# A hybrid GLA/SGU and MoE layer on one core: expert 0's seventh and eighth weight piece in places of their own

## The chip, the core and the metric

The kernel runs on one core of a Trainium2 chip. The core has five engines that each work through a queue of their own: TensorE (matrix products, with its weight loads as a second row in the profile), VectorE, ScalarE, GpSimd (called POOL in the profile) and SyncE (SP), which here only issues transfers. Sixteen transfer engines, shared by all queues, move data between the device memory and the core's on-chip memory. The metric is the device time of one execution in microseconds; lower is better.

## What is computed

One layer over 512 sample tokens and 128 prompt tokens of width 1024, all in fp32. A mixer (gated linear attention and a spatial gating unit) is followed by a mixture of experts in which each of 16 experts chooses its tokens, 64 of the sample and 16 of the prompt:

```python
def ec_moe(x, router_w, w1, w3, w2):
    ...
    probs = jax.nn.softmax(jnp.matmul(xf.astype(jnp.float32), router_w.astype(jnp.float32)), axis=-1)
    cap = EC_CAPACITY_FACTOR * N // N_EXPERTS
    gates, idx = lax.top_k(probs.T, cap)
    xe = xf[idx]
    h = jax.nn.silu(jnp.einsum('ecd,edf->ecf', xe, w1)) * jnp.einsum('ecd,edf->ecf', xe, w3)
    ye = jnp.einsum('ecf,efd->ecd', h, w2) * gates[..., None].astype(x.dtype)
    out = jnp.zeros_like(xf).at[idx.reshape(-1)].add(ye.reshape(-1, D))
    return out.reshape(b, T, D)

def trunk_layer(...):
    ...
    x = x + gate1 * jnp.matmul(jnp.concatenate([o, s], axis=-1), w_out)
    h2 = rmsnorm(x, norm2_w) * (1.0 + scale2) + shift2
    x = x + gate2 * ec_moe(h2, router_w, w1, w3, w2)
```

A final RMSNorm gives the outputs. Each expert has 3 x 2048 x 1024 fp32 weights, 24 MB.

## The kernel before

The trunk (mixer, routing) takes about the first 333 us, the sixteen experts the rest. All weights come through a ring of six slots of 2 MB in on-chip memory (`ring`, 4096 fp32 values in each of 128 partitions per slot). In the trunk three of the slots (0 to 2) hold weights and the other three hold queries, keys, values and gates. An expert's weights are twelve pieces of one slot each: numbers m = 0 to 7 are the up weights (w1 and w3 in turn, two of eight slices of the inner dimension each), 8 to 11 the down weights. The text calls them piece 1 to piece 12, so piece n is m = n - 1. Piece m of any expert goes to slot `EXPERT_SLOT[m % RING]`, slots 3, 4, 5, 2, 0, 1 in this order, and since twelve is twice six the order is the same for every expert.

SyncE issues the loads in program order (`load_expert_chunk`, line 587, the transfer itself line 596), each after a wait that its slot has been read (`wait_trunk_chunk_read` for what the trunk left in the slot, `wait_expert_chunk_read` for the piece six back). TensorE waits for a piece in `wait_expert_chunk` by a count on the slot's semaphore. Expert 0's first three pieces go as soon as the mixer's outputs are done (line 626 and on), the fourth when the last conditioning weights have been read, the fifth and sixth when the two halves of the output weights have been read; the fifth waits also for `gathered` (line 628), the landing of the row fetch below. The seventh and all later pieces wait for the piece six back.

The rows themselves: the residual rows `x` are saved to device memory by GpSimd, tile by tile of 128 tokens (`save_rows`, line 695, counted in `acc_saved`), as are the normed rows `xn2`, which lie in `feat` (line 697, `xn2_saved`). Tiles 0 to 3 are sample tokens, tile 4 the prompt. When the sample's routing is known (`slotsS`, the places of each expert's tokens), GpSimd fetches expert 0's 64 sample rows from the saved normed rows with an indirect transfer (line 730, `gathered`); TensorE turns them (line 1236) and begins expert 0's products. The prompt's rows are routed and fetched a little later (line 736), while expert 0 is under way. For later experts three indirect transfers (`gather`, line 701) fetch the rows one expert ahead, and after each expert its results are added to the saved residual rows (line 749).

On TensorE the up products are line 1273, the down products lines 1289 (sample) and 1300 (prompt); every fp32 product stands as two records in the trace, so an expert has 384 + 128 + 64 = 576 records. Expert 0 is special: over its first five pieces TensorE does two of three parts of the slots first (32 records a piece), with routing work of the prompt between them, then the third part of these five (16 records each), then piece 6 (48 records) and pieces 7 and 8 (the first 32 of their 96 records read piece 7, the next 32 piece 8). Experts 1 to 14 run in a hardware loop, and the last is written out again: between its pieces 9 and 10 SyncE loads the finished residual rows (five of 512 KB, line 641) for the outputs of all rows that the last expert doesn't touch.

Of the kernel before, what the change touches and what calls it, by code (L numbers as in the profile page):

```python
# [25 lines left out]
D = 1024  # L26
KT = D // P
SAMPLE, PROMPT = 512, 128
TILES = (SAMPLE + PROMPT) // P
ST = SAMPLE // P  # L30
# [14 lines left out]
LAST = EXPERTS - 1  # L45
# [6 lines left out]
CHUNK_F = 4096  # L52
RING = 6
# [95 lines left out]
JOB, TRUNK_IN_BANK = job_numbers()  # L149
# [28 lines left out]
CHUNK_SLOT = [slot for c, slot in TRUNK_CHUNKS]  # L178
# [11 lines left out]


EXPERT_SLOT = [3, 4, 5, 2, 0, 1]
LOADS_BEFORE = [CHUNK_SLOT.count(s) for s in range(RING)]
EXPERT_LOADS = 12

def trunk_kernel(nc, x_prompt, x_sample, s0_f, s0_b, c, c_ctx, ada_w, ada_b, norm1_w, w_in, wa2_f, ba_f,
                 wa2_b, ba_b, gla_norm_w, sgu_norm_w, sgu_ws, sgu_bs, w_out, norm2_w, router_w, w1, w3, w2,
                 final_norm_w, table, pos_row, pos_col, y_prompt, y_sample, new_f, new_b):
    with ExitStack() as ctx:
        def sb(name, cols):  # L200
            return ctx.enter_context(nc.sbuf_tensor(name, [P, cols], F32))

        def sem(name):
            return ctx.enter_context(nc.semaphore(name))
# [19 lines left out]
        router_amp = sb("router_amp", 2 * KT * EXPERTS)[:].rearrange("p (k w e) -> p k w e", w=2, e=EXPERTS)  # L224
        group_sum = sb("group_sum", PART)[:]
        fold = sb("fold", P)[:]
        x = sb("x", TILES * D)[:].rearrange("p (t d) -> p t d", t=TILES)
        feat = sb("feat", TILES * D)
        hT = feat[:].rearrange("p (k n) -> p k n", k=KT)
        xn2 = feat[:].rearrange("p (t d) -> p t d", t=TILES)  # L230
# [116 lines left out]
        psum_filled = [sem(f"psum_filled{b}") for b in range(BANKS)]  # L347
        psum_stored = [sem(f"psum_stored{b}") for b in range(BANKS)]
        slot_loaded = [sem(f"slot_loaded{s}") for s in range(RING)]
        extra_loaded = {name: sem(f"extra_loaded_{name}") for name in EXTRA}  # L350
        qk_pair_loaded = [sem(f"qk_pair_loaded{c}") for c in range(PAIRS - 1)]
        ada_shift_loaded = [sem(f"ada_shift_loaded{c}") for c in range(PAIRS)]
# [150 lines left out]
        def chunk(slot):  # L503
            return ring[:, slot * CHUNK_F:(slot + 1) * CHUNK_F]
# [6 lines left out]
            pe.wait_ge(slot_loaded[slot], 16 * loads_up_to(n))  # L511
            return chunk(slot).rearrange("p (k n) -> p k n", k=KT)

        def wait_expert_chunk(pe, m, expert):
            slot = EXPERT_SLOT[m % RING]
            pe.wait_ge(slot_loaded[slot], 16 * (LOADS_BEFORE[slot] + m // RING + 1) + expert * (16 * EXPERT_LOADS // RING))
            return chunk(slot)

        def wait_trunk_chunk_read(sp, n):
# [46 lines left out]
        def _(sp):  # L566
# [7 lines left out]
            for c, (piece, loaded) in enumerate(first_pieces):  # L574
# [12 lines left out]
            def load_expert_chunk(m, expert):  # L587
                slot = EXPERT_SLOT[m % RING]
                if m < 8:
                    which, k2 = EXPERT_CHUNKS[m]  # L590
                    src = (w1, w3)[which][0, bass.ds(expert, 1)].rearrange("a (p k) n -> p (a k) n", p=P)[:, 2 * k2:2 * k2 + 2, :]
                    dst = chunk(slot).rearrange("p (k n) -> p k n", k=2)
                else:
                    src = w2[0, bass.ds(expert, 1)].rearrange("a (p k) n -> p (a k) n", p=P)[:, (m - 8) * 4:(m - 8) * 4 + 4, :]
                    dst = chunk(slot).rearrange("p (k n) -> p k n", k=4)
                sp.dma_start(dst, src).then_inc(slot_loaded[slot], 16)


            for n, ((name, col), slot) in enumerate(TRUNK_CHUNKS):
# [21 lines left out]

            wait_filled(sp, JOB["o", TILES - 1])
            sp.wait_ge(o_ready, TILES)
            for m in range(RING):
                if m >= 3:
                    wait_trunk_chunk_read(sp, chunk_before(EXPERT_SLOT[m], len(TRUNK_CHUNKS)))
                if m == 4:
                    sp.wait_ge(gathered, 16)
                load_expert_chunk(m, 0)
            for m in range(RING, EXPERT_LOADS):  # L630
                wait_expert_chunk_read(sp, m - RING, 0)
                load_expert_chunk(m, 0)
            with sp.Fori(1, LAST) as expert:
                for m in range(EXPERT_LOADS):
                    wait_expert_chunk_read(sp, m - RING, expert)
                    load_expert_chunk(m, expert)
# [20 lines left out]
        def _(pool):  # L657
# [68 lines left out]
            wait_filled(pool, JOB["o", ST])  # L726
            nc.gpsimd.memset(xe[:, :, SLOTS:PADDED], 0.0).then_inc(xe_zeroed, 1)
            pool.wait_ge(xn2_saved, 16 * ST)
            wait_stored(pool, JOB["slotsS",])
            pool.indirect_dma_start(out=xe_rows[0:CAP_S, :], out_offset=None, in_=xn2_dram[0:SAMPLE, :],  # L730
                                    in_offset=bass.IndirectOffsetOnAxis(ap=slot_first_s[0:CAP_S, 0:1], axis=0)).then_inc(gathered, 16)
# [42 lines left out]
        def _(pe):  # L774
# [490 lines left out]
            def expert_products(expert, first=False, last=False):  # L1265
# [11 lines left out]
                    return mm  # L1277

                def up_chunk(which, k2):
                    return wait_expert_chunk(pe, EXPERT_CHUNKS.index((which, k2)), expert).rearrange("p (k n) -> p k n", k=2)  # L1280

                def down_sample(i, w):

# [18 lines left out]
                    return mm  # L1302

                def down_chunk(i):
                    return wait_expert_chunk(pe, 8 + i, expert).rearrange("p (k n) -> p k n", k=4)

                if not first:
                    pe.wait_ge(xe_ready, expert)
# [978 lines left out]
```

## Time and profile before

| | us |
|---|---|
| median of 3 runs | 1336.98 (1335.88 to 1337.0) |
| the profiled execution | 1337.34 |
| its span in the profile | 1335.5 |
| TensorE's matmuls busy | 1319.6 (99%) |
| TensorE's weight loads busy | 469.9 (35%) |
| VectorE busy | 462.4 (35%) |

The span is the time between the first and the last instruction; what lies around it is 1.84 us. A busy TensorE means that a matmul was under way, so what matters is where it waits and for whom. The chain is followed back from the last instruction, from each step to what released it. For a transfer the time from its issue to its landing counts its queueing too. The profile shows the granted clock of TensorE as a share of its full 2.4 GHz; 0.5 is its other level, 1.2 GHz.

### The profile page before, as it was taken

To read this page: it belongs to the slowest core of one execution; us is meant where nothing else is said; L and a number is where in the kernel's file an instruction comes from. 1 tells how busy PE (TensorE), PEld (TensorE's weight loads), DVE (VectorE), ACT (ScalarE), POOL (GpSimd) and SP (SyncE) were. 2 spreads that over 40 slices of the span, in tenths; PEclk is the share of its full clock that TensorE was granted. 3 is DMA by queue.
4 is the path that set the end of the run, shared out by engine and by line. 5 is a ranking of instruction groups with operands and counts; after the bars stand their busy time and mean duration, and the time that the engine had idled before them with its cause. 6 is when DMAs were issued, how large, how long until landed. Compare 5 with 4: busy or idle time off the path is not lost.

```text
span 1335.5 us, 24267 instructions
## 1 busy us (share of the span) xinstructions
PE 1319.6 (99%) x10761; PEld 469.9 (35%) x10761; DVE 462.4 (35%) x850; ACT 170.5 (13%) x277; POOL 109.4 (8%) x119
## 2 busy tenths in 40 slices
PE   8999999999999999999999999999999999999997
PEld 3544555554333333333333333333333333333332
DVE  3189886977130403122121214041221212130405
ACT  3443624123100000000000000000000000000002
POOL 0300000110110101010000001010101000000000
PEclk8999999999999999999999999999999999999999
DMA  9733731247799999999999999999999999999996
GB/s 315 254 126 134 252 118 34 78 159 287 285 425 419 424 420 414 431 415 431 415 427 419 427 420 426 420 423 422 415 430 416 428 418 427 420 425 421 427 408 248
DMA packets 64350, 470.88 MB, mean 353 GB/s; under 512 B 5686, under 2 KB 17795, under 8 KB 39739
## 3 DMA queue, kind: packets, MB, share of 16 engines
q1 hardware_dynamic: 57184, 451.56, 81.6%
q0 software_dynamic: 6320, 18.45, 4.5%
q8 instruction: 26, 0.43, 0.1%
q10 hardware_dynamic: 810, 0.37, 0.1%
q14 instruction: 10, 0.07, 0.0%
HBM read 456.99 MB, written 13.37 MB: 352 GB/s over the span
## 4 chain that ended last, share of the span: by engine, by line
PE 94%; DMA 2%; DVE 1%; SPq 1%; issue 1%; ACT 0%; POOLq 0%; POOL 0%; DVEq 0%
PE psum L1273 48%; PE psum L1289 16%; PE psum L1300 8%; PE psum L843 8%; PE psum L1117 4%; PE psum L885 2%; PE psum L1059 2%; DMA ring<-in_exp_w_dram 2%; PE psum L930 1%; PE psum L1069 1%; SPq L578 1%; DMA ring<-in_ada_w_dram 1%; PE psum L786 0%; PE psum L1023 0%; PE psum L1028 0%
## 5 line engine op out<-in xcount | busy, mean ns | idle before, releaser
L1273 PE MATMUL psum<-ring,both 128*32 128x512 f32 x6144 | 664.6, 593 | 0.6 <-issue 0.6
L1273 PEld LDWEIGHTS psum<-ring,both 128*32 128x32 f32 x6144 | 199.4, 110 | 457.5 <-issue 457.3
L2206 DVE TENSOR_TENSOR both<-both,psum 128x512 f32<-128x512 f32 x48 | 50.3, 1049 | 555.7 <-PE psum L1273 555.7
L1289 PE MATMUL psum<-ring,both 128*32 128x512 f32 x2048 | 231.3, 592 | 0.0
L1627 ACT ACTIVATE both<-psum 128x512 f32<-128x512 f32 x48 | 28.7, 597 | 934.0 <-PE psum L1273 934.0
L1289 PEld LDWEIGHTS psum<-ring,both 128*32 128x32 f32 x2048 | 66.6, 110 | 153.2 <-issue 153.2
L1300 PE MATMUL psum<-ring,both 128*32 128x512 f32 x1024 | 118.7, 592 | 0.1
L843 PE MATMUL psum<-ring,feat 128*128 128x512 f32 x240 | 104.3, 593 | 0.0
L701 POOL DMA_INDIRECT both<-xn_dram,both x45 | 49.5, 1100 | 579.3 <-DVE both L2217 569.8
L2236 DVE SCALAR_TENSOR_TENSOR both<-psum,both 64x512 f32<-64x512 f32 x32 | 24.0, 750 | 178.1 <-PE psum L1300 177.9
L1117 PE MATMUL psum<-ring,both 128*128 128x512 f32 x160 | 71.2, 596 | 0.0
L843 PEld LDWEIGHTS psum<-ring,feat 128*128 128x128 f32 x240 | 45.1, 190 | 55.2 <-issue 55.1
L1300 PEld LDWEIGHTS psum<-ring,both 128*32 128x32 f32 x1024 | 33.2, 110 | 76.9 <-issue 75.6
L1713 DVE SCALAR_TENSOR_TENSOR both<-ring,silu_c,both 128x512 f32<-128x512 f32 x88 | 58.8, 744 | 0.0
L749 POOL DMA_INDIRECT acc_dram<-both x15 | 22.0, 1467 | 267.2 <-DVE both L2251 267.2
L1117 PEld LDWEIGHTS psum<-ring,both 128*128 128x128 f32 x160 | 29.5, 190 | 32.9 <-issue 32.9
L2210 DVE STREAM_TRANSPOSE both<-both 128x512 f32<-128x512 f32 x48 | 34.2, 712 | 1.7
L885 PE MATMUL psum<-feat,ring 128*128 128x512 f32 x64 | 29.1, 597 | 0.0
L1059 PE MATMUL psum<-feat,ring 128*128 128x512 f32 x64 | 28.0, 595 | 0.0
L2217 DVE STREAM_TRANSPOSE both<-both 128x256 f32<-128x256 f32 x45 | 25.2, 616 | 0.0
L2251 DVE SCALAR_TENSOR_TENSOR both<-psum,both 64x512 f32<-64x512 f32 x30 | 22.5, 750 | 6.7 <-PE psum L1289 6.5
L2242 DVE TENSOR_TENSOR both<-both 32x512 f32<-32x512 f32 x32 | 21.8, 683 | 0.8
(312 smaller groups left out, 627.7 us busy)
## 6 DMA issues: line engine op xcount, KB each, us to landing
ring<-in_exp_w_dram SPq DMA_DIRECT2D x192, 2048.0 KB, 17.9
ring<-in_ada_w_dram SPq DMA_DIRECT2D x8, 2048.0 KB, 7.9
ring<-in_w_in_dram SPq DMA_DIRECT2D x4, 2048.0 KB, 11.1
ring<-in_ada_w_dram SPq DMA_DIRECT2D x6, 1024.0 KB, 11.6
ring<-in_w_out_dram SPq DMA_DIRECT2D x2, 2048.0 KB, 10.0
acc_dram<-x POOLq DMA_DIRECT2D x5, 512.0 KB, 3.0
xn_dram<-feat POOLq DMA_DIRECT2D x5, 512.0 KB, 5.7
x<-acc_dram SPq DMA_DIRECT2D x5, 512.0 KB, 18.1
```

The costliest lines, as they stand in the source:

```text
L701: pool.indirect_dma_start(out=xq[:, part, :], out_offset=None, in_=xn2_dram.rearrange("t (a n) -> (t a) n", a=4), in_offset=bass.IndirectO ...
L843: mm = nc.tensor.matmul(bank(n), hT[:, kt, t * P:(t + 1) * P], w[:, kt, :], start=(kt == 0), stop=(kt == KT - 1))
L885: return nc.tensor.matmul(bank(JOB["qkS", m]), w[:, kt, m * P:(m + 1) * P], hT[:, kt, 0:SAMPLE], start=(kt == 0), stop=(kt == KT - 1))
L1059: mm = nc.tensor.matmul(bank(n), w[:, kt, gr * P:(gr + 1) * P], hT[:, kt, 0:SAMPLE], start=(kt == 0), stop=(kt == KT - 1))
L1117: mm = nc.tensor.matmul(bank(n), mix, w[:, kt, :], start=(kt == 0), stop=(kt == KT - 1))
L1273: mm = nc.tensor.matmul(role_bank(role)[f4 * PART:(f4 + 1) * PART, :], xe[:, kt, part * PART:(part + 1) * PART], w[:, kt % 2, f4 * 512:(f4 ...
L1289: mm = nc.tensor.matmul(role_bank("Y_A")[at:at + PART, :], h[:, c, part * PART:(part + 1) * PART], w[:, f, half * 512:(half + 1) * 512], s ...
L1300: mm = nc.tensor.matmul(role_bank("Y_B")[at:at + PART, :], h[:, c, 2 * PART:PADDED], w[:, f + odd, half * 512:(half + 1) * 512], start=(c ...
L1627: role_stored(nc.scalar.activation(silu_h[:, r % 2, :], role_bank(role), ACT.Silu), role)
L1713: ins = nc.vector.scalar_tensor_tensor(sums[:, w, :], rows[:, kt, :], scale, sums[:, w, :], ALU.mult, ALU.add)
L2206: role_stored(nc.vector.tensor_tensor(h_rows[:, part, :].rearrange("p (c a) -> p a c", a=PART), silu_h[:, part % 2, :].rearrange("p (a c) ...
L2210: nc.vector.transpose(h[:, :, part * PART:(part + 1) * PART], h_rows[:, part, :].rearrange("p (c a) -> p c a", a=PART))\
```

## The change

Expert 0's pieces 7 and 8 get places outside the ring: piece 7 lies over residual rows of tiles 0 to 3 (`x`, 4096 values a partition), piece 8 over the normed rows of the same tiles (`feat`). Each has a semaphore of its own (`side_loaded`). SyncE's order for expert 0 is now 1, 2, 3, 4, 5, 7, 6, 8, 9 and on: piece 5 no longer waits for the row fetch, piece 7 waits until the four residual tiles are saved, scaled and turned, piece 6 has the wait for the row fetch, and piece 8 waits until the four normed tiles are saved. Pieces 9 to 12 of expert 0 take the slots that pieces 1 to 4 leave, expert 1's first two those of pieces 5 and 6, and so the ring's assignment is turned by two slots from there on (`place_of`). Expert 1's loads are written out, and SyncE's loop runs from expert 2. GpSimd's fetch of the sample rows waits for the four residual saves too.

On SyncE, from the last load of the trunk to the loop over the experts, before:

```order
L605 DMA ring<-in_ada_w_dram 128x8x512 [waits gate2_step]
L596 DMA ring<-in_exp_w_dram 128x4096 [waits o_ready,psum_filled3]
L596 DMA ring<-in_exp_w_dram 128x4096 x2
L596 DMA ring<-in_exp_w_dram 128x4096 [waits gate2_step]
L596 DMA ring<-in_exp_w_dram 128x4096 [waits gathered,psum_filled0]
L596 DMA ring<-in_exp_w_dram 128x4096 [waits psum_filled1]
L596 DMA ring<-in_exp_w_dram 128x4096 [waits w13_read] x6
L633 UNCONDITIONAL_BRANCH
```

and now (`psum_filled0` and `psum_filled1` tell that the halves of the output product are done, `w13_read` and `w2_read` that a piece has been read):

```order
L634 DMA ring<-in_ada_w_dram 128x8x512 [waits gate2_step]
L625 DMA ring<-in_exp_w_dram 128x4096 [waits o_ready,psum_filled3]
L625 DMA ring<-in_exp_w_dram 128x4096 x2
L625 DMA ring<-in_exp_w_dram 128x4096 [waits gate2_step]
L625 DMA ring<-in_exp_w_dram 128x4096 [waits psum_filled0]
L625 DMA x<-in_exp_w_dram 128x4096 [waits psum_filled2,xn2_ready,acc_saved]
L625 DMA ring<-in_exp_w_dram 128x4096 [waits gathered,psum_filled1]
L625 DMA feat<-in_exp_w_dram 128x4096 [waits xn2_saved]
L625 DMA ring<-in_exp_w_dram 128x4096 [waits w13_read] x6
L625 DMA ring<-in_exp_w_dram 128x4096 [waits w2_read] x3
L625 DMA ring<-in_exp_w_dram 128x4096 [waits psum_filled6]
L625 DMA ring<-in_exp_w_dram 128x4096 [waits w13_read] x6
```

Piece 5 stands alone with the wait for its slot, the load into `x` comes ahead of the one that waits for the row fetch, the load into `feat` behind it, and expert 1's twelve loads stand ahead of the loop.

On GpSimd, from the sample's row fetch over the prompt tile's saves to the prompt's row fetch, before:

```order
L727 MEMSET both 128x8x16 [waits psum_filled3]
L730 DMA both<-xn_dram,both 64x1024 [waits psum_stored7,xn2_saved]
L695 DMA acc_dram<-x 128x1024 [waits x1_ready]
L697 DMA xn_dram<-feat 128x1024 [waits xn2_ready]
L733 DMA both<-in_final_norm_w_dram 128x1024
L736 DMA both<-xn_dram,both 16x1024 [waits slots_ready,xn2_saved]
```

and now:

```order
L767 MEMSET both 128x8x16 [waits psum_filled3]
L771 DMA both<-xn_dram,both 64x1024 [waits psum_stored7,acc_saved,xn2_saved]
L735 DMA acc_dram<-x 128x1024 [waits x1_ready]
L737 DMA xn_dram<-feat 128x1024 [waits xn2_ready]
L774 DMA both<-in_final_norm_w_dram 128x1024
L777 DMA both<-xn_dram,both 16x1024 [waits slots_ready,xn2_saved]
```

The order is the same; the sample fetch (L730, now L771) waits for one semaphore more.

The diff, cut to its core:

```diff
-LOADS_BEFORE = [CHUNK_SLOT.count(s) for s in range(RING)]
 EXPERT_LOADS = 12
+SIDE = {6: "x_rows", 7: "xn2_rows"}
+FIRST_ORDER = [0, 1, 2, 3, 4, 6, 5, 7, 8, 9, 10, 11]
+
+def place_of(m, expert):
+    turn = m if expert == 0 and m < RING else m - len(SIDE) if expert == 0 else m + EXPERT_LOADS - len(SIDE)
+    return EXPERT_SLOT[turn % RING]
+
+def loads_before(m, expert):
+    slot = place_of(m, expert)
+    first = [place_of(i, 0) for i in range(EXPERT_LOADS) if i not in SIDE and (expert > 0 or i < m)]
+    own = [place_of(i, 1) for i in range(m)] if expert > 0 else []
+    return CHUNK_SLOT.count(slot) + first.count(slot) + own.count(slot)
...
+        side = {6: x_rows[:, 0:CHUNK_F], 7: feat[:, 0:CHUNK_F]}
+
+        def wait_expert_chunk(pe, m, expert, first=False):
+            if first and m in SIDE:
+                pe.wait_ge(side_loaded[m], 16)
+                return side[m]
...
-            for m in range(RING):
-                if m >= 3:
+            for m in FIRST_ORDER:
+                if m == 6:
+                    sp.wait_ge(acc_saved, 16 * ST)
+                    sp.wait_ge(xn2_ready, ST)
+                    wait_filled(sp, JOB["hT", ST - 1, 1])
+                elif m == 7:
+                    sp.wait_ge(xn2_saved, 16 * ST)
+                elif m >= 8:
+                    wait_expert_chunk_read(sp, m - 8, 0)
+                elif m >= 3:
                     wait_trunk_chunk_read(sp, chunk_before(EXPERT_SLOT[m], len(TRUNK_CHUNKS)))
-                if m == 4:
+                if m == 5:
                     sp.wait_ge(gathered, 16)
-                load_expert_chunk(m, 0)
-            for m in range(RING, EXPERT_LOADS):
-                wait_expert_chunk_read(sp, m - RING, 0)
-                load_expert_chunk(m, 0)
-            with sp.Fori(1, LAST) as expert:
+                load_expert_chunk(m, 0, first=True)
+            for m in range(EXPERT_LOADS):
+                if m < 2:
+                    wait_expert_chunk_read(sp, m + 4, 0)
+                else:
+                    wait_expert_chunk_read(sp, m - RING, 1)
+                load_expert_chunk(m, 1)
+            with sp.Fori(2, LAST) as expert:
...
             pool.wait_ge(xn2_saved, 16 * ST)
+            pool.wait_ge(acc_saved, 16 * ST)
             wait_stored(pool, JOB["slotsS",])
```

## Rows read from the trace of the kernel before

**Rows 1.** The page's first part: busy time, share of the span, instructions

```profile
PE 1319.6 (99%) x10761; PEld 469.9 (35%) x10761; DVE 462.4 (35%) x850; ACT 170.5 (13%) x277; POOL 109.4 (8%) x119
```

**Rows 2.** Who waited for whom (total, times, longest): matmuls 331-1320; weight loads 1264-1336

```profile
PE psum L1236 <- DMA both<-xn_dram,both: 0.7, 1, 0.7
...
PEld psum L1300 <- DMA ring<-in_exp_w_dram: 1.4, 2, 1.0
```

**Rows 3.** The chain that ended last, in order of time: start, duration, what

```profile
327.50 4.03 DMA both<-xn_dram,both
...
333.25 3.31 PE psum L1273 x16
...
353.31 25.89 PE psum L1273 x240
...
399.80 41.20 PE psum L1273 x384
...
1265.00 25.79 PE psum L1273 x240
...
1290.81 22.26 DMA ring<-in_exp_w_dram
```

**Rows 4.** Who SyncE's queue waited for: total, times, longest

```profile
SPq L596 <- PE psum L1273: 585.3, 126, 24.2
```

**Rows 5.** Line 596, the one piece issued between 358.6 and 358.8: issue to landing

```profile
DMA to landing us min/median/max: 12.0/12.0/12.0
```

**Rows 6.** The same for all pieces, those of 400 to 470, those of 1244 to 1270

```profile
DMA to landing us min/median/max: 7.1/17.9/22.7
...
DMA to landing us min/median/max: 17.9/21.3/22.4
...
DMA to landing us min/median/max: 13.3/13.6/14.2
```

**Rows 7.** Stretches: length, busy PE, PEld, DVE, ACT, POOL; PEclk, DMA share, GB/s

```profile
320.00:327.00 7.00, 5.87 (x16) 2.71 (x15) 6.25 (x28) 0.00 (x0) 0.00 (x0) 1.00 0.13 53
...
333.00:337.00 4.00, 3.75 (x36) 1.48 (x40) 0.97 (x4) 2.84 (x4) 1.06 (x2) 0.61 0.89 360
...
708.00:770.00 62.00, 62.00 (x582) 18.73 (x578) 13.61 (x21) 1.79 (x3) 4.80 (x4) 1.00 1.01 422
```

**Rows 8.** Transfers between 320 and 332 in 40 slices of 0.3 us

```profile
GB/s 355 382 300 123 0 14 27 27 14 0 0 0 0 0 0 0 0 0 0 0 0 0 0 0 0 0 0 0 0 0 96 191 164 341 82 0 0 410 423 396
```

**Rows 9.** Line 695, residual rows' saves: the one issued at 253, that at 308

```profile
DMA to landing us min/median/max: 3.0/3.0/3.0
...
DMA to landing us min/median/max: 11.3/11.3/11.3
```

**Rows 10.** Residual loads on the page; the weight loads' waits in the last expert

```profile
x<-acc_dram SPq DMA_DIRECT2D x5, 512.0 KB, 18.1
...
1313.11 0.16 PEld L1300 LDWEIGHTS psum<-ring,both 128*32 128x32 f32 x8 [0.96 <-DMA ring<-in_exp_w_dram]
...
1317.98 0.13 PEld L1300 LDWEIGHTS psum<-ring,both 128*32 128x32 f32 x4 [0.42 <-DMA ring<-in_exp_w_dram]
```

**Rows 11.** Transfers between 311.5 and 317.5: all packets, those of weights (q1), of saves (q0)

```profile
DMA packets 269, 2.52 MB, mean 419 GB/s; under 512 B 21, under 2 KB 21, under 8 KB 147
...
q1 hardware_dynamic: 137, 1.98, 78.8%
q0 software_dynamic: 131, 0.52, 21.2%
```

**Rows 12.** Line 697, the normed rows' save issued at 314.1

```profile
DMA to landing us min/median/max: 8.8/8.8/8.8
```

**Rows 13.** Line 701, later experts' fetches: in 349 to 352, in 400 to 1300

```profile
DMA to landing us min/median/max: 2.9/3.3/3.7
...
DMA to landing us min/median/max: 7.0/7.8/9.5
```

**Rows 14.** In order of time on TensorE: the output product for the prompt tile

```profile
314.44 9.61 PE L1117 MATMUL psum<-ring,both 128*128 128x512 f32 x22
```

More of the change, by code:

```diff
@@ L226, in trunk_kernel @@
         fold = sb("fold", P)[:]
-        x = sb("x", TILES * D)[:].rearrange("p (t d) -> p t d", t=TILES)
+        x_rows = sb("x", TILES * D)
+        x = x_rows[:].rearrange("p (t d) -> p t d", t=TILES)
         feat = sb("feat", TILES * D)
@@ L349, in trunk_kernel @@
         slot_loaded = [sem(f"slot_loaded{s}") for s in range(RING)]
+        side_loaded = {m: sem(f"side_loaded_{name}") for m, name in SIDE.items()}
         extra_loaded = {name: sem(f"extra_loaded_{name}") for name in EXTRA}
@@ L512, in wait_trunk_chunk @@
             return chunk(slot).rearrange("p (k n) -> p k n", k=KT)
-        def wait_expert_chunk(pe, m, expert):
-            slot = EXPERT_SLOT[m % RING]
-            pe.wait_ge(slot_loaded[slot], 16 * (LOADS_BEFORE[slot] + m // RING + 1) + expert * (16 * EXPERT_LOADS // RING))
+        side = {6: x_rows[:, 0:CHUNK_F], 7: feat[:, 0:CHUNK_F]}
[3 more added lines that the diff above has]
+                return side[m]
+            at = 0 if first else 1
+            slot = place_of(m, at)
+            if first:
+                pe.wait_ge(slot_loaded[slot], 16 * (loads_before(m, at) + 1))
+            else:
+                per_expert = EXPERT_LOADS // RING
+                pe.wait_ge(slot_loaded[slot], 16 * (loads_before(m, at) + 1 - per_expert) + expert * (16 * per_expert))
             return chunk(slot)
@@ L586, in _, with load_expert_chunk @@
                     .then_inc(qk_pair_loaded[c] if c < PAIRS - 1 else slot_loaded[2], 16)
-            def load_expert_chunk(m, expert):
-                slot = EXPERT_SLOT[m % RING]
+            def load_expert_chunk(m, expert, first=False):
+                slot = place_of(m, 0 if first else 1)
+                place, loaded = (side[m], side_loaded[m]) if first and m in SIDE else (chunk(slot), slot_loaded[slot])
                 if m < 8:
@@ L591, in load_expert_chunk @@
                     src = (w1, w3)[which][0, bass.ds(expert, 1)].rearrange("a (p k) n -> p (a k) n", p=P)[:, 2 * k2:2 * k2 + 2, :]
-                    dst = chunk(slot).rearrange("p (k n) -> p k n", k=2)
+                    dst = place.rearrange("p (k n) -> p k n", k=2)
                 else:
                     src = w2[0, bass.ds(expert, 1)].rearrange("a (p k) n -> p (a k) n", p=P)[:, (m - 8) * 4:(m - 8) * 4 + 4, :]
-                    dst = chunk(slot).rearrange("p (k n) -> p k n", k=4)
-                sp.dma_start(dst, src).then_inc(slot_loaded[slot], 16)
+                    dst = place.rearrange("p (k n) -> p k n", k=4)
+                sp.dma_start(dst, src).then_inc(loaded, 16)
             for n, ((name, col), slot) in enumerate(TRUNK_CHUNKS):
@@ L623, in _ @@
             sp.wait_ge(o_ready, TILES)
-            for m in range(RING):
-                if m >= 3:
+            for m in FIRST_ORDER:
[8 more added lines that the diff above has]
+                elif m >= 3:
                     wait_trunk_chunk_read(sp, chunk_before(EXPERT_SLOT[m], len(TRUNK_CHUNKS)))
-                if m == 4:
+                if m == 5:
                     sp.wait_ge(gathered, 16)
-                load_expert_chunk(m, 0)
-            for m in range(RING, EXPERT_LOADS):
-                wait_expert_chunk_read(sp, m - RING, 0)
-                load_expert_chunk(m, 0)
-            with sp.Fori(1, LAST) as expert:
+                load_expert_chunk(m, 0, first=True)
+            for m in range(EXPERT_LOADS):
+                if m < 2:
+                    wait_expert_chunk_read(sp, m + 4, 0)
+                else:
+                    wait_expert_chunk_read(sp, m - RING, 1)
+                load_expert_chunk(m, 1)
+            with sp.Fori(2, LAST) as expert:
                 for m in range(EXPERT_LOADS):
@@ L1279, in up_chunk @@
                 def up_chunk(which, k2):
-                    return wait_expert_chunk(pe, EXPERT_CHUNKS.index((which, k2)), expert).rearrange("p (k n) -> p k n", k=2)
+                    return wait_expert_chunk(pe, EXPERT_CHUNKS.index((which, k2)), expert, first).rearrange("p (k n) -> p k n", k=2)
                 def down_sample(i, w):
@@ L1304, in down_chunk @@
                 def down_chunk(i):
-                    return wait_expert_chunk(pe, 8 + i, expert).rearrange("p (k n) -> p k n", k=4)
+                    return wait_expert_chunk(pe, 8 + i, expert, first).rearrange("p (k n) -> p k n", k=4)
                 if not first:
```

## The prediction

> **What bounds the kernel now.** I read the busy shares first, then who waits for whom on TensorE, then the chain that ended last, then the landings of the weights. TensorE is busy 99% of the span [rows 1]. In the whole expert stage its matmuls have one wait of 0.7 us, for the row fetch, and its weight loads wait 1.4 us in two pieces for the ring, both in the last expert [rows 2]. The chain says the same from the other side: from 399.80 to 1265.00 us lie fourteen experts in a row, 865.2 / 14 = 61.80 us each, every one of them TensorE's own [rows 3]. So the stage moves at TensorE's pace and SyncE waits for TensorE, not the reverse: SyncE's issues of expert pieces sat 585.3 us behind the up products that free the slots [rows 4].
>
> The weights are nevertheless close to the edge, and the landings show how close. Below, piece n is the n-th 2 MB load of an expert. Expert 0's piece 8 is issued at 358.7 and lands 12.0 us later, at 370.7 [rows 5]. TensorE first reads it 176 records into the run that starts at 353.31 (240 records in 25.89 us, 0.108 us each): 353.31 + 19.0 = 372.3 [rows 3]. That is 1.6 us of slack, the smallest of the start. Then landings get quicker: 21.3 us in the middle of 400 to 470, 13.6 us in 1244 to 1270 [rows 6]; the transfers catch up by some 0.55 us an expert (7.7 / 14).
>
> **The two pieces loaded early.** They go where the transfer queues are nearly empty: the DMA share is 0.13 between 320 and 327 us [rows 7], and nothing moves from 324 until the row fetch's data at 329 [rows 8]. Piece 5 (its slot is free when TensorE has read the first half of the output weights, six records into the run that starts at 314.44, at 317 us [rows 14]) and piece 7 (when the residual rows 0 to 3 are saved; the last save was issued at 308 and took 11.3 us, so 319.3 [rows 9]) now follow piece 4 without a gap. Two pieces are 4.2 MB; at the 422 GB/s of the steady stage [rows 7] 5.0 us each, 9.9 us together. Pieces 6 and 8 go after the fetch, as pieces 5 and 6 did before. On TensorE's path this brings nothing in expert 0, because no piece was late there. It buys slack: expert 0 has two pieces less to fetch after 357 us, so landings from there on stand about 9.9 us earlier.
>
> **Where the slack does pay.** Only in the last expert. There five loads of the residual rows (512 KB each, 18.1 us to landing) go between pieces 9 and 10, and piece 11 needs 22.26 us [rows 3, 10]. TensorE waits 0.96 us for it and 0.42 us for piece 12 [rows 10]. With the queue 9.9 us shorter after expert 0, and shrinking 0.55 us an expert until a piece takes its bare time (the quickest of all takes 7.1 us [rows 6]), landings at 1244 to 1270 should take some 7 us instead of 13.6 [rows 6]. The last pieces then land about 6 us earlier and both waits go: **-1.4 us**, with 0 as the other end. Everything behind them (the prompt rows' sums, the last rows' norm, the last store) shifts along; nothing else was late there by the chain.
>
> **What the early pieces cost.** The fetch of expert 0's sample rows is on the path: issued at 327.50, 4.03 us, and TensorE sat waiting for it [rows 2, 3]. Before, piece 5 was held until it had landed, so it ran on an idle queue. Now the queues, which fell idle at about 321 [rows 8], are busy 9.9 us longer, until 331. The fetch's first data move at 329 and its last before 330.6 [rows 8]; it is 64 rows of 4 KB, four for each of 16 transfer engines. How the two kinds share is to be seen at 311.5 to 317.5: 131 packets of the save (4 KB) beside 137 of the weights' queue, 21 of these tiny, so about one for one [rows 11]. A piece is eight 16 KB packets on each transfer engine (2048 KB / 16 / 16 KB), so one takes 5.0 / 8 = 0.62 us. While weights move, each of the fetch's four turns costs 0.62 us more: from 329 to 331 two or three turns, +1.2 to +1.8 us. A second piece of cost: the save of normed rows 3, which the fetch waits for, was issued at 314.1 and landed 8.8 us later, at 322.9, with the weights ending at 321 [rows 12]; with weights all along I give it the 11.3 us of the residual's save [rows 9] and its place behind it, so 325.5 to 327.5. The fetch cannot start before 327.5 for the slots' sake; so nothing up to 0.9 us. Bounds from the nearest rows: below, nothing, since a fetch alone on the queue can't get faster by company; above, the gathers of later experts under full load take 7.8 us against 3.3 us unloaded for eight packets an engine [rows 13], half of that for four, 2.3 us; the saves take 11.3 against 3.0 us for eight packets [rows 9], half 4.2 us; with 0.9 us for the late save 5.1 us. The weights' end at 331 cuts that, so I take **+1.8 us**, nearer the low end.
>
> The Trainium skill, DMA: Bandwidth & Descriptors, section Queues, rings and completion order, says that a transfer engine changes queue only after a whole packet, typically 9 to 17 descriptors. By that rule the fetch's four would pass in one turn: either at once, and the sum is rival 1's, or after all that is left of piece 7, at 331, and the sum is 0.5 us more than mine (an estimate). The count of one for one speaks for short turns; since it can't tell which of the two queues' packets hold how many descriptors, the rule raises rival 1's chance by a few hundredths.
>
> **The clock.** The granted clock is 1.00 between 320 and 327 and 0.61 between 333 and 337 [rows 7], a stretch at 1.2 GHz after TensorE had sat idle for slots and rows: the first 16 records took 3.31 us, where at 0.108 us each they take 1.72 [rows 3], so 1.6 us lost. With products starting 1.8 us later, the low stretch can pass in the wait (-1.4) or come twice (+1.6). I take **+0.2 us**.
>
> **The rest.** The fetch gets a wait for four residual saves; they are in at 319.3, 8 us before it. On POOL's queue stand behind it the prompt rows' saves and the prompt fetch; they shift with it, as do pieces 6 and 8, so their order among themselves stays. SyncE's new wait for those saves stands before piece 6 only, which waits for the fetch anyway. Reading weights from other places costs TensorE nothing that a row shows; its list of products is the same.
>
> **Sum.** The profiled execution took 1337.34 us (span 1335.5); the median of the runs shown is 0.36 below. 1337.34 + 1.8 + 0.2 - 1.4 = 1337.94; less 0.36: **1337.6 us**.
>
> **Rivals.**
> 1. No collision: pieces 5 and 7 are in before the fetch's data move, or pass between them. For it: only 2 us of overlap. Against: 9.9 us of transfers behind a queue that ended at 321. -1.4 + 0: 1335.6. By the count of one for one it would have 0.17; the rule above makes it 0.20.
> 2. Slower, by the fetch under weights: piece 7 starts late, moves on past 333 us, and all four turns and the late save count: +4.2 + 0.9 + 0.2 - 1.4 = +3.9, 1340.9. It decides from the point where fetch and clock together cost 4.1 us. For it: the saves' 11.3 us. Against: the end at 331. Chance 0.13.
> 3. The weights bind after all, and each early piece is worth its 5.0 us: 1336.98 - 9.9 = 1327.1. For it: 422 GB/s and a share of 1.01 in a middle expert [rows 7]. Against: no wait of TensorE for the ring in fourteen experts. Chance 0.03. The Trainium skill, Perfetto Trace Analysis, section Identifying the Most-Contended Engine, would have it so: it judges TensorE not by matmul busy time but by its weight loads, and these fill 18.73 of 62 us [rows 7]. The trace disagrees so far, by the landings that stand ahead of their reads.
> 4. It doesn't do what it says at the end: residual loads and pieces 10 to 12 still queue up and the 1.4 us stay: +2.0, 1339.0. For it: five loads of 512 KB (6 us) still go in between. Chance 0.07.
>
> **How the numbers follow.** The forecast (fetch late by 0.8 to 2.6 us, waits at the end gone) has 0.57. Its own range is 1336.0 to 1339.0. For 8 in 10 I need rival 1 at the low end and a part of rival 4 at the high one: 1335.3 to 1340.0. A measurement of this kernel tells 0.2%, 2.7 us, from no change. Faster by more: rival 3 and the small part of rival 1 in which the low clock passes as well, 0.05. Slower by more: rival 2 and the upper edge of rival 4, 0.15. Within: 0.80.
>
> **What would show it.** Right: pieces 5 and 7 issued at 317 to 320, the fetch landing at 332.5 to 334, landings of expert 1's pieces 8 to 10 us quicker, a DMA share under 1 in the later experts, no TensorE wait for weights at the end, 61.80 us an expert as before. Wrong: a fetch of 4 us (rival 1) or over 7 us (rival 2), an expert shorter than 61.80 us (rival 3), a wait for piece 11 that stays (rival 4).

## The result, and the profile after

The median of 11 runs of the changed kernel is 1340.05 us (1338.22 to 1341.36), beside 1336.98 us for 11 runs of the kernel before: a ratio of 1.0024, with a 95% interval of 1.0015 to 1.0033. The change costs 3.1 us, 2.4 more than the 0.6 us that the forecast came to. The profiled execution took 1339.31 us (span 1337.5), 2.0 us more than that of before. One run of each kernel among those counted further on took far longer (2842 and 1997 us); it is in no median, ratio or count of this text.

The chain that ended last, in order of time (start, duration, what), shows where these 2.0 us arise. The rows answer to [rows 3].

```profile
327.30 6.45 DMA both<-xn_dram,both
...
335.47 3.29 PE psum L1314 x16
...
355.50 25.89 PE psum L1314 x240
...
1267.19 41.20 PE psum L1314 x384
...
1311.82 5.15 PE psum L1341 x48
...
1320.40 1.76 PE psum L1341 x16
```

The row fetch is issued 0.2 us earlier than before and takes 6.45 us in place of 4.03, 2.42 us more. Expert 0's products begin at 335.47 in place of 333.25 (+2.2), the run of 240 records at 355.50 in place of 353.31 (+2.2), and the last expert at 1267.19 in place of 1265.00 (+2.2). So the whole loss is there before expert 1 begins, and fourteen experts neither add to it nor give any of it back: they take 61.80 us each, as before. Only the last expert returns something: from its start to the start of the last 16 down products it takes 53.21 us, against 53.47 before, 0.26 us less.

Who waited for whom on TensorE, first its matmuls from 331 to 1322, then its weight loads from 1264 to the end (total, times, longest), for [rows 2]:

```profile
PE psum L1277 <- DMA both<-xn_dram,both: 3.1, 1, 3.1
...
PEld psum L1314 <- issue: 28.7, 96, 0.3
PEld psum L1330 <- issue: 11.4, 38, 0.3
PEld psum L1341 <- issue: 4.8, 16, 0.3
```

The wait for the fetch went from 0.7 to 3.1 us, the same 2.4 us. The weight loads' wait for the ring is gone; what stands there instead is 0.3 us of idle time between loads, which ends by itself.

What the early pieces did buy is seen in the landings: issue to landing of the pieces issued between 400 and 470, then those between 1244 and 1270 (minimum, median, maximum), and the page's rows for all pieces and for the residual loads of the last expert; then a middle expert's stretch (length; busy time of PE, PEld, DVE, ACT, POOL; granted clock, DMA share, GB/s). They answer to [rows 6, 10, 7].

```profile
DMA to landing us min/median/max: 10.8/12.4/13.5
...
DMA to landing us min/median/max: 10.8/11.0/12.2
...
ring<-in_exp_w_dram SPq DMA_DIRECT2D x190, 2048.0 KB, 12.4
x<-acc_dram SPq DMA_DIRECT2D x5, 512.0 KB, 15.0
...
708.00:770.00 62.00, 62.00 (x580) 18.72 (x576) 13.61 (x21) 1.79 (x3) 4.81 (x4) 1.00 1.01 420
```

From 21.3 to 12.4 us: at the median, the pieces issued in expert 1's time land nearly 9 us sooner after their issue. TensorE's busy time in the stretch stays at 62.00 of 62, and the transfers still show a share of 1.01. The lead is real and worth nothing to an engine that had no wait.

How the fetch was held up shows in the packets of each queue (q1 carries the weights, q0 the fetch and the saves; packets, MB, share of 16 engines), from 327 to 330 and from 330 to 334, for [rows 8, 11]:

```profile
q1 hardware_dynamic: 80, 1.31, 101.8%
...
q0 software_dynamic: 220, 0.77, 57.5%
q1 hardware_dynamic: 18, 0.03, 3.7%
```

From 327 to 330 only weights move, the rest of piece 7. From 330 on almost nothing but q0 does. Before, the fetch's first data moved at 329, alone; now at 330, when the weights end, 1 us later. The remaining 1.4 us fit a second companion, the save of the prompt's residual rows, which GpSimd issues at the same time in both kernels (start, us, before and then after):

```profile
329.98 0.57 POOL L695 DMA_DIRECT2D acc_dram<-x  x1 [1.49 <-DVE x L1941]
...
329.76 0.56 POOL L735 DMA_DIRECT2D acc_dram<-x  x1 [1.47 <-DVE x L1982]
```

Before, its data came behind those of the fetch, from 331. Now the queue moves without a break from 330 to 333, more than the fetch's own 0.26 MB, and the fetch lands only behind that: the two share the engines. No run here takes that save away, so this split of the 2.4 us is read from the packets, not tested.

### The profile page after: what moved, and what is told of

It is laid out like the page before. It is cut to its first block, busy times and chain, and to the rows that moved or that the text cites. A ratio compares the mean times of both kernels' runs of the same rounds, so it can differ in the third digit from the quotient of the medians.

```text
span 1337.5 us, 24252 instructions
## 1 busy us (share of the span) xinstructions
PE 1322.0 (99%) x10761; PEld 470.8 (35%) x10761; DVE 462.6 (35%) x850; ACT 170.5 (13%) x277; POOL 109.3 (8%) x119
## 4 chain that ended last, share of the span: by engine, by line
PE 97%; DVE 1%; issue 1%; DMA 0%; ACT 0%; POOL 0%; POOLq 0%; DVEq 0%
PE psum L1314 49%; PE psum L1330 16%; PE psum L1341 8%; PE psum L884 8%; PE psum L1158 4%; PE psum L926 2%; PE psum L1100 2%; PE psum L1110 1%; PE psum L971 1%; PE psum L904 1%; PE psum L891 1%; DMA both<-xn_dram,both 0%; PE psum L827 0%; PE psum L1064 0%; PE psum L1069 0%
## 5 line engine op out<-in xcount | busy, mean ns | idle before, releaser
L1314 PE MATMUL psum<-ring,both 128*32 128x512 f32 x6048 | 654.2, 593 | 0.6 <-issue 0.6
L1314 PEld LDWEIGHTS psum<-ring,both 128*32 128x32 f32 x6048 | 196.3, 110 | 450.3 <-issue 450.1
L1330 PE MATMUL psum<-ring,both 128*32 128x512 f32 x2048 | 231.3, 592 | 0.0
L1330 PEld LDWEIGHTS psum<-ring,both 128*32 128x32 f32 x2048 | 66.6, 110 | 153.2 <-issue 153.2
L1341 PE MATMUL psum<-ring,both 128*32 128x512 f32 x1024 | 118.5, 592 | 0.0
L1341 PEld LDWEIGHTS psum<-ring,both 128*32 128x32 f32 x1024 | 33.3, 110 | 76.6 <-issue 76.6
## 6 DMA issues: line engine op xcount, KB each, us to landing
ring<-in_exp_w_dram SPq DMA_DIRECT2D x190, 2048.0 KB, 12.4
```

The source lines that it names most:

```text
L1314: mm = nc.tensor.matmul(role_bank(role)[f4 * PART:(f4 + 1) * PART, :], xe[:, kt, part * PART:(part + 1) * PART], w[:, kt % 2, f4 * 512:(f4 ...
L1330: mm = nc.tensor.matmul(role_bank("Y_A")[at:at + PART, :], h[:, c, part * PART:(part + 1) * PART], w[:, f, half * 512:(half + 1) * 512], s ...
L1341: mm = nc.tensor.matmul(role_bank("Y_B")[at:at + PART, :], h[:, c, 2 * PART:PADDED], w[:, f + odd, half * 512:(half + 1) * 512], start=(c ...
```

## The experiments

Two theories at the start. **Held up:** the loss is the fetch that meets weights still moving when its data are due, and it disappears where none move. **Ring:** something in the turned ring or in the places outside it costs time in every expert. The runs e1 to e4 then ask where the threshold lies and what it costs.

**e1, piece 7 behind the fetch too.**

```diff
                 if m == 6:
+                    sp.wait_ge(gathered, 16)
                     sp.wait_ge(acc_saved, 16 * ST)
                     sp.wait_ge(xn2_ready, ST)
```

> The changed kernel with one wait more: piece 7 too waits for the landing of the sample's row fetch; piece 5 stays early. Theory A (all of the loss is the fetch, held up by weights that still move when its data should start at 329 us): piece 5 is in at 327, the fetch takes 4.0 to 4.3 us again instead of 6.45, and the time is that of before less the 0.26 us of the last expert, 1336.7 (ratio 0.9998, within 0.1%). Theory B (the places outside the ring, the turned ring or GpSimd's extra wait cost it): the fetch may be quick, but the time stays 2 to 3 us over before. Theory C (the piece that matters is the fifth, let go of its wait): fetch 5 us or more, time 1 to 2 us over before.

Measured: 1337.57 us (11 runs), ratio 1.0009 [1.0000, 1.0018]. The chain of this run:

```profile
327.22 4.03 DMA both<-xn_dram,both
...
332.97 3.37 PE psum L1315 x16
...
348.29 4.24 DMA both<-xn_dram,both
```

The places, the turned ring, the early fifth piece and the added wait are all still there, and the fetch is back at 4.03 us. That speaks for held up and against ring. The third row is new. Pieces 7, 6 and 8 now go out together behind the fetch and are still moving when the prompt rows' fetch is issued: 4.24 us in place of the 2.7 that it took on an idle queue (in e4 below), and it is on the path, where TensorE waits 0.2 us for it. The time is 0.9 us above theory A's 1336.7; what makes the rest of that stays open.

**e2, the fifth piece behind the fetch as well** (all four pieces go out behind it).

```diff
-                if m == 5:
+                if m == 4:
                     sp.wait_ge(gathered, 16)
```

> The changed kernel with the wait for the row fetch back on piece 5, so that pieces 5, 7, 6 and 8 all go behind it; places outside the ring and the turned ring stay. Theory A: fetch 4.0 us, time 1336.7 as in the kernel with piece 7 alone held (both within 0.1% of before); the wait for weights in the last expert is gone or under 0.3 us, since two slots more are still in play, and from the start of the last expert's up products to the end of the prompt rows' down products it takes 55.0 us instead of 55.2. Theory B: 2 to 3 us over before although the queue is idle at the fetch.

A miss. The fetch was indeed short, but the kernel was the second slowest of all: 1342.93 us (5 runs), ratio 1.0047 [1.0033, 1.0060]. Chain and TensorE's waits:

```profile
347.51 7.74 DMA both<-xn_dram,both
...
PE psum L1302 <- DMA both<-xn_dram,both: 4.6, 1, 4.6
```

Four pieces behind the first fetch are still moving at 347.5, and the prompt rows' fetch takes 7.74 us. I had looked at one fetch; there are two, some 20 us apart, and the gap between them holds fewer than four pieces.

**e4, no piece held for the fetch.**

```diff
-                if m == 5:
-                    sp.wait_ge(gathered, 16)
```

> The changed kernel with no weight piece held for the row fetch: piece 6 goes when its slot is read (324 us), piece 8 right behind it, so weights move without a gap until 341 us. It prices the fetch under load that doesn't end. By turns, one packet each (the step of my prediction): data start some 1.5 us late, four turns of 0.62 us more, fetch 7.5 to 8.5 us, time 3.5 to 4.5 us over before, 1341. By saturation (the 6.45 us of the changed kernel are already the full price): fetch 6.5 us, time 2 to 3 us over before. By order (the fetch's data come only when the weights before it are through): fetch 13 us or more, time 9 us or more over before.

1343.23 us (5 runs), ratio 1.0053 [1.0040, 1.0067]. The chain's row of the fetch, TensorE's wait, and the packets from 331 to 337.5:

```profile
327.31 10.17 DMA both<-xn_dram,both
...
PE psum L1275 <- DMA both<-xn_dram,both: 6.8, 1, 6.8
...
q1 hardware_dynamic: 131, 1.90, 84.4%
q0 software_dynamic: 116, 0.41, 17.4%
```

With weights that don't end, the two queues do take turns: 131 packets to 116. That was the picture of the prediction, but at a higher price than its turns gave (7.5 to 8.5 us). The microsecond from 333 to 334 shows why:

```profile
q1 hardware_dynamic: 16, 0.26, 85.7%
q0 software_dynamic: 16, 0.07, 19.2%
```

Sixteen packets of each queue are one of each per transfer engine, if they are spread evenly, so a turn took 1.0 us and not the 0.62 of the prediction. The fetch also needs five turns and not four: before, it moved 80 packets between 329 and 331, 64 rows and 16 tiny ones. Data first moved at about 331.5, 4.2 us after the issue. Before, on an idle queue, it was 1.5 us.

**e5, half of piece 7 early, half behind the fetch.** Two loads of 1 MB in place of one, the first where piece 7 stood, the second right behind the fetch and ahead of piece 6; TensorE waits for both.

```diff
-                pe.wait_ge(side_loaded[m], 16)
+                pe.wait_ge(side_loaded[m], 32 if m == 6 else 16)
...
+                    load_half_seven(1)
+                if m == 6:
+                    load_half_seven(0)
+                    continue
```

> The changed kernel with piece 7 in two loads of 1 MB: the first early, the second behind the row fetch. Half the dose: the weights ahead of the fetch end at 327.5 to 328.5 instead of 330. Theory A: the fetch's data start within 0.5 us of before, fetch 4.0 to 4.8 us, time 0 to 0.6 us over before (1336.7 to 1337.5). If the loss grows in proportion to what is loaded early and not from the point where it meets the fetch, the fetch takes 5.2 us and the time is 1.2 us over before.

1336.46 us (11 runs), ratio 1.0000 [0.9990, 1.0009]; in the chain

```profile
328.53 4.03 DMA both<-xn_dram,both
```

Half the amount has no effect at all, so the price does not follow the amount. Weights that end before the fetch's data are due (here by about 329.5, with the first data at 330) cost nothing; in the changed kernel they end 1 us after that point and cost all of the loss. (The fetch is issued 1.2 us later here because TensorE is already that late at 20 us; the second execution of the changed kernel below is late in the same way. No profile of the kernel before is.) It is also the best form of the change: the fetch free, nearly all the lead kept, and still no gain to be measured.

**e3, the fifth piece alone**, in the kernel before:

```diff
-                if m == 4:
+                if m == 5:
                     sp.wait_ge(gathered, 16)
```

> The kernel before with one line moved: the wait on gathered stands ahead of piece 6 of expert 0 in place of piece 5, so that the fifth piece goes out as soon as its tile is free, as in the changed kernel; pieces 6 to 8 stay behind the row fetch, in the places and the turn of the kernel before. Theory (only weights that still move when the fetch's data is due, at about 329, hold it up; the fifth piece, which landed at 327.1 in the changed kernel, does not): fetch 4.0 to 4.3 us, products of expert 0 at the same time after the fetch, each further expert 61.80 us, and the time of the kernel before within 0.1 per cent (1335.6 to 1338.3). Rival (any weights queued when the fetch is issued cost it in proportion, a third of the held-up 2.4 us for the fifth piece): fetch about 4.8 us, time about 1337.8 to 1338.3. Rival (the lead in the ring is worth time): the fifth piece some 4 us earlier makes the pieces behind it earlier and the time 1335.6 or less.

1336.84 us (12 runs), ratio 1.0001 [0.9993, 1.0010]; chain:

```profile
326.90 3.89 DMA both<-xn_dram,both
...
332.51 1.92 PE psum L1273 x16
...
1307.50 5.19 PE psum L1300 x48
```

As held up has it: the fifth piece is neutral, so, with e1 and e5, piece 7 alone carries the loss. Two rows surprised me. The first 16 products take 1.92 us, where they took 3.31 before [rows 3]: this execution had no low clock. And the last expert runs 48 down products in 5.19 us without the ring in the chain, in a kernel whose last pieces go out as before. Both asked for more executions.

**Both kernels once more.**

> The changed kernel, once more, for a second profiled execution and more runs beside the two filled ones. Theory: the sample rows' fetch takes 6.0 to 7.0 us and TensorE waits 2.7 to 3.6 us for it in every execution; what differs between executions is the granted clock where expert 0's products begin (first 16 records 1.9 us at full clock, 3.3 us where it is low). Median 1339.5 to 1340.5. Rival (the fetch itself varies from run to run, and a bad draw makes the median): another fetch by over 1 us.

> The kernel before, once more, for a second profiled execution. Theory: fetch 3.9 to 4.1 us, and either a low clock at the first products as in the first profile (first 16 records 3.3 us, span about 1335.5) or none (1.9 us, span about 1333.5). Rival (the clock does the same in every execution and the spread of the runs lies elsewhere): 3.3 us again at another span.

The changed kernel: 1340.1 us (10 runs), ratio 1.0022 [1.0013, 1.0031]. The kernel before was run once, 1336.76 us. The chain of the first, then the chain of the second and its weight loads' wait for the ring in the last expert:

```profile
328.52 6.51 DMA both<-xn_dram,both
...
336.79 3.64 PE psum L1314 x16
```

```profile
327.10 4.00 DMA both<-xn_dram,both
...
332.81 3.31 PE psum L1273 x16
...
1264.87 41.20 PE psum L1273 x384
...
1309.50 5.15 PE psum L1300 x48
...
1318.08 1.76 PE psum L1300 x16
...
PEld psum L1300 <- DMA ring<-in_exp_w_dram: 0.9, 2, 0.6
```

The fetch repeats to 0.06 us in both kernels, so its 2.4 to 2.5 us are no draw. The clock does vary: low at the first products in both executions of the changed kernel (3.29, 3.64), in two of three with the queues of before (3.31, 3.31, 1.92). And the kernel before, run again, loses nothing at the end: its weight loads still wait 0.9 us for the ring, but the 48 products take 5.15 us, and from the last expert's start to its last 16 down products it is 53.21 us, both as after the change. The 0.26 us of the first profile were that one execution's.

**e6 and e7, spare products in the wait.** The kernel already has spare products (matmuls into a free bank, whose result nobody reads) ahead of the fetch. e6 adds nine to the changed kernel, e7 four.

```diff
             route_turn(ST)
+            spare_products("XS", (0,), 9)
             pe.wait_ge(gathered, 16)
```

> The changed kernel with nine more spare products on TensorE (128x384, 0.36 us each, into a bank that is free) between the residual turn and the wait for the sample rows, so that the 3.1 us in which it sat idle are filled. The fetch is untouched. Theory A (the loss of the change is the fetch's 2.4 us plus a low clock that comes more often after a 3.1 us idle wait): first 16 products 1.9 us in place of 3.3, fetch still 6.0 to 7.0 us, median 1 to 1.6 us below the changed kernel's, 1338.4 to 1339.0. Theory B (the clock has no part in the loss): median as the changed kernel's within 0.5 us. Either way not below the kernel before, as the fetch still lands 2 us late.

> The changed kernel with four spare products (two records of 0.32 us each, 2.6 us together, after the eighteen records of 5.8 us of the run with nine) in the idle wait for the sample rows' fetch, which is 3.1 to 3.2 us long. Theory A (a low clock after that idle wait is a part of the loss): TensorE is done with them before the rows are in, the first 16 products take 1.9 us and not 3.3 to 3.6, median 1.4 to 1.7 us below the changed kernel's: 1338.4 to 1338.8. Theory B (the clock has no part): as the changed kernel within 0.5 us, 1339.6 to 1340.6. Either way the fetch stays at 6.0 to 7.0 us and the time above the kernel before.

TensorE in order of time, e6 and then e7 (start, busy us, engine, line, form, count, and idle time before):

```profile
330.40 5.97 PE L1139 MATMUL psum<-consts 128*128 128x384 f32 x18
336.30 1.09 PE L1278 MATMUL psum<-consts,both 64*128 64x64 f32 x8
337.98 1.92 PE L1315 MATMUL psum<-ring,both 128*32 128x512 f32 x16 [0.58 <-issue]
```

```profile
330.37 2.75 PE L1139 MATMUL psum<-consts 128*128 128x384 f32 x8
333.75 1.09 PE L1278 MATMUL psum<-consts,both 64*128 64x64 f32 x8 [0.63 <-DMA both<-xn_dram,both]
335.42 2.93 PE L1315 MATMUL psum<-ring,both 128*32 128x512 f32 x16 [0.58 <-issue]
```

e6 missed its time, 1340.55 us (7 runs), because I had mis-sized the filling: each spare product is two records, so nine took 5.97 us and held the products up by 2.5 us. Its clock row is clear, though: 1.92 us for the first 16, no low clock. e7, with 2.75 us of filling, came to 1339.02 us (12 runs), ratio 1.0009 [1.0000, 1.0019]: 1.1 us below the changed kernel, between its two theories and nearer to A. That is not firm: the intervals of the two ratios overlap, and the runs of the kernel before made beside them have medians that differ as much (1337.17 and 1338.32). Its profiled execution, with 0.63 us idle left, still had a low clock, a little later (2.93 us for the first 16): from the fetch's landing to the third run of 16 products it took 5.51 us, the changed kernel 5.44. So that filling doesn't prevent it every time.

**e8 and e9, the same in the kernel before**, with one spare product and with three.

> The kernel before with one spare product (0.65 us) in its 0.6 to 0.7 us of idle wait for the fetch. Theory A (the low clock at expert 0's first products comes from what TensorE idles just before, and one spare product is enough): first 16 products always 1.9 us, no run with a span near 1335.1 or 1336.5, median 1335.4 to 1335.8. Theory B (0.65 us more work does not decide it): the clock falls in the same share of the runs, median as before within 0.7 us.

> The same with three spare products (1.95 us), which hold the products of expert 0 up by some 1.3 us. Theory A: clock full in every run, 1.6 us saved where it was low and 1.3 us lost in all, median 1336.2 to 1337.0 with less spread than before. Theory B: the clock falls as before, median 1.3 us above it, about 1338.2.

```profile
330.52 0.81 PE L1098 MATMUL psum<-consts 128*128 128x384 f32 x2
331.35 1.09 PE L1237 MATMUL psum<-consts,both 64*128 64x64 f32 x8
333.02 1.92 PE L1274 MATMUL psum<-ring,both 128*32 128x512 f32 x16 [0.58 <-issue]
```

These are e8's rows; TensorE goes from the spare product straight to the sample rows' turn. e8: 1335.48 us (12 runs), ratio 0.9984 [0.9974, 0.9993], 0.16% faster than the kernel before, and so the fastest of the kernels here. Eight of its 12 runs lie below 1336.0 us; of 93 runs of the kernel before it was 25. e9: 1336.53 us (12 runs), ratio 0.9994 [0.9985, 1.0003], where theory A has it; 1.0 us above e8, for 1.1 us that its products start later. Both medians are theory A's. Its "no run" near a span of 1335.1 or 1336.5 was too strong: four of e8's twelve runs are 1 to 3 us longer than the rest. Their mean granted clock (0.999 in three of them, 0.995 to 0.998 in the rest) doesn't speak for a low clock there; a late start as in e5 would fit those three, but no profile of such a run was taken.

## Why the prediction was wrong

**Right.** TensorE bounds the expert stage, so the lead in the ring is worth nothing there: 61.80 us an expert, with landings 9 us quicker. Rival 3 falls with that. The rule of the Trainium skill on which it leant (Perfetto Trace Analysis, Identifying the Most-Contended Engine) would have put the bound in the weights; the trace disagrees, since 9 us of lead changed nothing. Pieces 5 and 7 went out when the prediction said (316.98 and 318.94 us), the fetch landed within its 332.5 to 334 (333.75), and landings in expert 1's time came nearly the 10 us quicker; by 1244 to 1270 they stood at 11.0 us, not at the 7 that the prediction expected there. A DMA share under 1 in later experts did not come: 1.01 as before. The late save landed at 325.3, just below the 325.5 to 327.5 given, and cost nothing. The place of the loss, the fetch, was right, as e1 and e5 show by giving it back.

**Wrong: the wait at the end, -1.4 us.** This is the step that failed. The 0.96 and 0.42 us of [rows 10] are waits of the weight loads. These run ahead of the matmuls and have some 0.3 us of idle time before many of them anyway; a load can wait while matmuls before it still run. [rows 2] showed it: the matmuls' list had one wait, for the fetch, and none for the ring. A wait that isn't in the matmuls' list was priced as if it were. Matmul time gained between the profiled executions was 0.26 us, and the kernel before, run again, had none to give. The other end that I gave this term, 0, was the value to take: 1.1 to 1.4 us of the 2.4 us that the forecast missed. The time came out between rival 4's 1339.0 and rival 2's 1340.9, just above the range, and for neither one's reason: the waits did not stay, and the late save added nothing.

**Mis-sized: the fetch, +1.8 us.** It was 2.42 and 2.51 us in two executions. The size came near by a wrong picture: two or three turns of 0.62 us while weights move. In fact the fetch moved nothing while they did, and began when they ended, 330 and not 331. The prediction also had the save of the prompt's residual rows shift with the fetch, at no cost; it was issued at its old time and, by the packets, shared the engines with the fetch. Of the two outcomes that the prediction drew from the Trainium skill (DMA: Bandwidth & Descriptors, Queues, rings and completion order), "after all that is left of piece 7" was the one that came, and its estimate of 0.5 us more than mine, 2.3 us, was nearer. It isn't the whole of it: in e4 the same two queues took turns packet by packet, 131 to 116. What decides between these no run here shows. Against a long supply of weights the turns were too few and too cheap, as e4's packets show: 10.17 us, +6.1 us, where the prediction's upper bound for the fetch, the late save included, was 5.1.

**Mis-sized: the clock, +0.2 us.** The stretch neither passed in the wait nor came twice: 3.29 us for 16 records, against 3.31 before, so between the two profiled executions the term is 0. Between the medians it seems to be more. The kernel before has runs that are shorter by about the 1.4 us between 3.31 and 1.92: 25 of 93 below 1336.0 us. With the fetch's 2.45 us on top, the changed kernel should have such runs below 1338.45; of its 21 runs one is (1338.22). That makes 0.3 us in the mean (an estimate), and its second execution lost 0.3 us more than the first (3.64 to 3.29): there the granted clock was 0.50 from 335 to 340 throughout, against 0.67 in the first. The lowest runs of e7 and e8, both with spare products, stand 2.7 us apart (1337.70 and 1334.98), near the fetch's 2.4 to 2.5.

**The sum again:** 1336.98 + 2.45 (fetch) - 0.1 (end, between the 0.26 of one execution and the 0 of another) + 0.3 to 0.6 (clock) = 1339.6 to 1339.9, measured 1340.05. The clock's term is the least sure of them: it rests on runs without a profile, and its size to half a microsecond stays open. The late start is a second candidate for a part of it: the changed kernel's first profile doesn't have those 1.2 us and its second does, and no run here shows how often either kernel starts late. With 0 for the end and 2.3 for the fetch the forecast would have been 1339.5.

## What to carry to other kernels

Price a wait by the engine's matmuls, not by the weight loads that run ahead of them, and take it from more than one execution when it is near a microsecond. When transfers are moved earlier, list every small fetch on the path that they will still be moving under (here two, 20 us apart): in these runs big loads that ended before its data were due were free, and those that ran on cost it more than their own rest. More lead in a ring is worth nothing until a read is late.

## What the runs showed of the hardware

A fetch of 64 rows of 4 KB took 3.89 to 4.05 us alone, 6.45 to 6.78 us where weights moved for some 3 us more after its issue (80 packets, 1.3 MB from 327 to 330 in the first profile), and 10.17 us under weights that didn't end; with 1 MB less ahead of it, in e5, 4.03.

The granted clock at the start of the expert stage differs between executions of one program. Stretches from 330 to 335 and 335 to 340 us (columns as above; the clock is third from the right), the kernel before in its second execution and then e8:

```profile
330.00:335.00 5.00, 3.77 (x26) 2.02 (x28) 1.68 (x5) 2.40 (x5) 0.15 (x1) 0.82 0.87 306
335.00:340.00 5.00, 5.00 (x54) 2.27 (x50) 0.99 (x5) 1.86 (x4) 1.06 (x2) 0.84 1.01 423
```

```profile
330.00:335.00 5.00, 4.41 (x44) 2.59 (x46) 1.67 (x5) 2.40 (x5) 0.34 (x1) 1.00 0.84 295
335.00:340.00 5.00, 5.00 (x59) 1.73 (x52) 1.82 (x10) 3.52 (x9) 1.05 (x2) 1.00 0.99 415
```

At 0.82 and 0.84 a part of each stretch ran at the lower level, 1.2 GHz; the first 16 products then take 3.31 us in place of 1.92. Before it fell, TensorE had idled 0.64 us for the fetch and 0.58 us behind the rows' turn; with one spare product in the first of these gaps the clock held at 1.00 in e8's profiled execution, and more of its runs were short. The gap is not the whole cause: e3, with 0.54 us of idle before the rows' turn and the same 0.58 behind it, kept its clock without a spare product. So did e2, whose gap was no shorter than that of e1 (0.71 us, and 3.37 for the first 16):

```profile
331.30 1.09 PE L1277 MATMUL psum<-consts,both 64*128 64x64 f32 x8 [0.72 <-DMA both<-xn_dram,both]
332.98 1.92 PE L1314 MATMUL psum<-ring,both 128*32 128x512 f32 x16 [0.58 <-issue]
```

The same gap thus goes with either clock, and what decides between them stays open.
